# One VectorE copy, six products, one pair of sums and one set of transposes moved or recast in a hybrid encoder block

## The edit

- VectorE copies the turned meta probabilities of attention step 1 (`turned_p(1)`) ahead of the low part of a tile's features (`prep_lo(TILES + 1)`); they stood in the other order.
- On TensorE, blocks 0 and 1 of `outer(PRE - 3, 0)`, six products, are issued ahead of the sums of tile 15 (`suffix(NT - 2)`), and blocks 2 and 3 behind them.
- The sums of tile 16 (`suffix(NT - 1)`) are two fp32r products on the parts `la_hi` and `la_lo` over 128 rows, with a constant whose rows from 32 on are zero, in place of one float32 product over 32 rows. ScalarE makes `la_hi` behind its two copies of turned attention rows, VectorE makes `la_lo` between its two. The fp32r constant is twice as wide and is copied once on GpSimd.
- The turns of the first half of tile 1's h are issued after block 4 of the last output half, not after block 5.

```diff
--- before.py
+++ after.py
@@ -80,7 +80,7 @@
 FILL = 2
 SPLIT_STEPS = (8, 10, 12)
 PARTS_FROM = TILES + 2
-PARTS = range(PARTS_FROM, NT - 1)
+PARTS = range(PARTS_FROM, NT)
 
 UNIT_STEPS = (5, 7, 9, 11, 14, 16)
 
@@ -151,7 +151,8 @@
     sbuf("ring_behind", [P, 16])
     cst = sbuf("cst", [P, HEAD_CST + 4 * P + 2])
     ident, snk, prev_mask = cst[:, 0:P], cst[:, P:P + HEADS], cst[:, P + HEADS:HEAD_CST]
-    later_chunk, fold, later, later_old = (cst[:, HEAD_CST + i * P:HEAD_CST + (i + 1) * P] for i in range(4))
+    later_chunk, fold, later = (cst[:, HEAD_CST + i * P:HEAD_CST + (i + 1) * P] for i in range(3))
+    later_all = cst[:, HEAD_CST + 2 * P:HEAD_CST + 4 * P]
     in_chunk = cst[:, HEAD_CST + 4 * P:HEAD_CST + 4 * P + 2]
     gains = sbuf("gains", [P, 3 * KT])
     g_in, g_mix, g_ffn = (gains[:, KT * i:KT * i + KT] for i in range(3))
@@ -236,7 +237,7 @@
         q_t = [early.enter_context(nc.sbuf_tensor(f"q_t{t}", [P, 2, 4, CHUNK], F32)) for t in range(TILES)]
     kd_hi = [sbuf1(f"kd_hi{i}", [P, KEYW], F32R) for i in range(2)]
     kd_lo = [sbuf1(f"kd_lo{i}", [P, KEYW], F32R) for i in range(2)]
-    later_r = sbuf1("later_r", [P, P], F32R)
+    later_r = sbuf1("later_r", [P, 2 * P], F32R)
     first.close()
 
 
@@ -539,7 +540,7 @@
         for pi in range(TILES + 1):
             x_roots(pi)
         pool.wait_ge(cst_in, 16 * CONSTS)
-        pool.tensor_copy(later_r[:, :], later).then_inc(later_ok, 1)
+        pool.tensor_copy(later_r[:, :], later_all).then_inc(later_ok, 1)
         for pi in range(TILES + 1, TILES + 6):
             x_roots(pi)
         pool.wait_ge(a_v_ok, 1)
@@ -885,6 +886,7 @@
 
         for t in range(TILES):
             turn_mix(t, B[t], att_view)
+        gate_hi(NT - 1)
         split()
         decays(NT - 1)
         split(until=("V2", 3))
@@ -1253,8 +1255,8 @@
         scores(1)
         turned_z(0)
         split(until=("R", 1))
+        turned_p(1)
         prep_lo(TILES + 1)
-        turned_p(1)
         log_gate(0)
         scores(2)
         split(until=("R", 2))
@@ -1314,8 +1316,9 @@
             dve.tensor_tensor(mix_rows(mt_lo, t, part), view(bank), mix_rows(mt_hi, t, part).bitcast(F32),
                               ALU.subtract).then_inc(mt_lo_ok, 1)
 
-        for t in range(TILES):
-            turn_mix(t, B[t], att_view)
+        turn_mix(0, B[0], att_view)
+        gate_lo(NT - 1)
+        turn_mix(1, B[1], att_view)
         split()
         decayed_k(NT - 1)
         split()
@@ -1675,36 +1678,35 @@
                 pe.wait_ge(la_lo_ok, n - PARTS_FROM + 1)
                 if n == PARTS_FROM:
                     pe.wait_ge(later_ok, 1)
-                pe.matmul(SUF[:, 0:KEYW], later_r[:, :], la_hi[:, :], start=True, stop=False)
-                pe.matmul(SUF[:, 0:KEYW], later_r[:, :], la_lo[:, :], start=False, stop=True).then_inc(suf_mm, 1)
+                sums = later_r[:, P:2 * P] if n == NT - 1 else later_r[:, 0:P]
+                pe.matmul(SUF[:, 0:KEYW], sums, la_hi[:, :], start=True, stop=False)
+                pe.matmul(SUF[:, 0:KEYW], sums, la_lo[:, :], start=False, stop=True).then_inc(suf_mm, 1)
                 return
             pe.wait_ge(la_ok, n + 1)
             pe.wait_ge(carry_ok, n - TILES + 1)
-            rows, sums = (OLD, later_old) if n == NT - 1 else (slice(0, P), later)
-
-            pe.matmul(SUF[:, 0:KEYW], sums[rows, :], la[i][rows, :], start=True, stop=True).then_inc(suf_mm, 1)
-
-        def outer(j, g):
-
-            if g == 0:
+            pe.matmul(SUF[:, 0:KEYW], later, la[i][:, :], start=True, stop=True).then_inc(suf_mm, 1)
+
+        def outer(j, g, blocks=range(4)):
+
+            if g == 0 and 0 in blocks:
                 pe.wait_ge(kd_ok, TILES + j + 1)
                 pe.wait_ge(t_lo_ok, j + 1)
                 if j == 0:
                     pe.wait_ge(att_ok, TILES)
                     pe.wait_ge(a_v_ok, 1)
-            i, b = j % 3, j % 2
-            for k in range(4 * g, 4 * g + 4):
+            slot, b = j % 3, j % 2
+            for k in (4 * g + i for i in blocks):
                 out, f = B[4 + k // 2][:, k % 2 * KEYW:k % 2 * KEYW + KEYW], slice(k * P, k * P + P)
                 if j == PRE - 1:
 
-                    e = pe.matmul(out, t_hi[i][OLD_ALL, f], kd_hi[b][OLD_ALL, :], start=False, stop=k % 2 == 1)
+                    e = pe.matmul(out, t_hi[slot][OLD_ALL, f], kd_hi[b][OLD_ALL, :], start=False, stop=k % 2 == 1)
                     if k % 2:
                         e.then_inc(at_mm, 1)
                     continue
 
-                pe.matmul(out, t_hi[i][:, f], kd_hi[b][:, :], start=j == 0 and k % 2 == 0, stop=False)
-                pe.matmul(out, t_hi[i][:, f], kd_lo[b][:, :], start=False, stop=False)
-                e = pe.matmul(out, t_lo[i][:, f], kd_hi[b][:, :], start=False, stop=False)
+                pe.matmul(out, t_hi[slot][:, f], kd_hi[b][:, :], start=j == 0 and k % 2 == 0, stop=False)
+                pe.matmul(out, t_hi[slot][:, f], kd_lo[b][:, :], start=False, stop=False)
+                e = pe.matmul(out, t_lo[slot][:, f], kd_hi[b][:, :], start=False, stop=False)
             if g == 1 and j < PRE - 1:
                 e.then_inc(outer_mm, 1)
 
@@ -1794,8 +1796,9 @@
         for t in range(TILES):
             turn_mix(t, mix_att[t], B[t])
         turn_z(NT - 1)
+        outer(PRE - 3, 0, range(2))
         suffix(NT - 2)
-        outer(PRE - 3, 0)
+        outer(PRE - 3, 0, range(2, 4))
         gate(NT - 1)
         outer(PRE - 3, 1)
         outer(PRE - 2, 0)
@@ -1906,12 +1909,11 @@
             pe.wait_ge(mt_lo_ok, TILES + t + 1)
             for half in range(2):
                 for k in range(4, KT):
-                    if k == 6 and t == TILES - 1:
-                        if half == 0:
-                            turn_h(0, 0)
-                            turn_h(0, 1)
-                        else:
-                            turn_h(1, 0)
+                    if k == 6 and t == TILES - 1 and half == 0:
+                        turn_h(0, 0)
+                        turn_h(0, 1)
+                    if k == 5 and t == TILES - 1 and half == 1:
+                        turn_h(1, 0)
                     if t == 0 and half == 0:
                         ready(("OUT", k))
                     e = out_half(k, t, half)
@@ -2088,7 +2090,7 @@
     after = t[:, None] > t[None, :]
     consts = np.concatenate([(same & after) / TAU, t[:, None] % CHUNK == t[None, :] % CHUNK,
                              (after | (t[:, None] == 0)) / TAU,
-                             ((t[:, None] > t[None, :] % OLD_ROWS) | (t[:, None] == 0)) / TAU,
+                             (((t[:, None] > t[None, :] % OLD_ROWS) | (t[:, None] == 0)) & (t[:, None] < OLD_ROWS)) / TAU,
                              (t[:, None] // CHUNK == np.arange(2)[None, :]) / TAU],
                             1).astype(np.float32)
     meta_consts = np.zeros((P, 4 * META + 4 * HD), np.float32)
```

## The computation

```python
G = jnp.cumsum(log_a..., axis=2)
G_tot = G[:, :, -1]
k_dec = kc * jnp.exp(G_tot[:, :, None] - G)
dS = jnp.einsum('bnthk,bnthv->nbhkv', k_dec, vc)
a_chunk = jnp.exp(G_tot)
S = a_c[..., None] * S + dS_c            # scan over chunks
o_g = jnp.einsum('bnthk,nbhkv->bnthv', qc, S_all)
...
h = h + jnp.concatenate([att, o_g], axis=-1) @ w_out[l]
u = rms_norm(h, ffn_norm_g[l])
h = h + (jax.nn.silu(u @ w_ffn_gate[l]) * (u @ w_ffn_up[l])) @ w_ffn_down[l]
```

## Where the time went without the edit

| what | value |
|---|---|
| median of 3 runs | 396.01 us (395.26 to 396.05) |
| profiled execution | 395.28 us, its span 393.5 us |
| TensorE matmul busy | 381.2 us (97% of the span) |
| VectorE busy | 280.0 us (71%) |
| ScalarE busy | 259.7 us (66%) |
| chain that ended last | 93% TensorE, 2% VectorE, 2% DMA, 1% ScalarE, 1% issue |
| DMA | 72.93 MB, mean 185 GB/s |

### Profiler output for the unedited kernel

How to read it: one execution, slowest core, us unless ns; L and a number is a source line. 1 busy time by engine, 2 the same in 40 slices (tenths; PEclk the granted TensorE clock), 3 DMA queues, 4 the chain that set the end, 5 groups by cost and what they waited for, 6 DMA issues and landing times.

```text
span 393.5 us, 7190 instructions; the slowest of 8 cores (391.9 to 393.5 us)
## 1 busy us (share of the span) xinstructions
PE 381.2 (97%) x2731; PEld 351.5 (89%) x2731; DVE 280.0 (71%) x518; ACT 259.7 (66%) x499; POOL 18.7 (5%) x44
## 2 busy tenths in 40 slices
PE   4999999999999999999999999999999999999994
PEld 2888787899999999989689999999999998888883
DVE  3657956488998999989785787757667676544335
ACT  4779759799998898585566776646474657344214
POOL 0011000023111021000000000000000000000000
PEclk9999999999999999999999999999999999999999
DMA  8999940087665563326443676757645585975002
GB/s 202 312 311 310 331 147 0 2 260 277 213 193 189 208 234 107 146 72 209 152 158 108 214 239 192 245 182 213 207 162 191 180 250 195 272 231 188 0 2 107
DMA packets 21747, 72.93 MB, mean 185 GB/s; under 512 B 2416, under 2 KB 3408, under 8 KB 21712
## 3 DMA queue, kind: packets, MB, share of 16 engines
q1 hardware_dynamic: 21424, 72.07, 56.9%
q10 hardware_dynamic: 288, 0.39, 0.3%
HBM read 71.40 MB, written 1.05 MB: 184 GB/s over the span
## 4 chain that ended last, share of the span: by engine, by line
PE 93%; DVE 2%; DMA 2%; ACT 1%; issue 1%; SPq 0%; DVEq 0%; ACTq 0%
PE bank L1936 10%; PE bank L1934 10%; PE bank L1935 10%; PE bank L1982 5%; PE bank L1981 5%; PE bank L1983 5%; PE bank L1503 4%; PE bank L1505 4%; PE bank L1504 4%; PE bank L1543 4%; PE bank L1544 4%; PE bank L1554 4%; PE bank L1705 3%; PE bank L1707 3%; PE bank L1706 3%; DMA raw<-w_in 2%
## 5 line engine op out<-in xcount | busy, mean ns | idle before, releaser
L1015 DVE SCALAR_TENSOR_TENSOR wl<-raw,gains,wh 128x512 fp32r<-128x512 f32 (+1 forms) x127 | 91.9, 779 | 17.4 <-ACT wh L615 17.2
L615 ACT ACTIVATE wh<-raw,gains 128x512 fp32r<-128x512 f32 (+1 forms) x127 | 85.6, 740 | 18.3 <-DMA raw<-w_gu 7.5
L1934 PE MATMUL bank<-ht_hi,wh 128*128 128x256 f32 x352 | 97.4, 277 | 0.1
L1935 PE MATMUL bank<-ht_lo,wh 128*128 128x256 f32 x352 | 97.2, 276 | 0.0
L1936 PE MATMUL bank<-ht_hi,wl 128*128 128x256 f32 x352 | 97.2, 276 | 0.0
L1934 PEld LDWEIGHTS bank<-ht_hi,wh 128*128 128x128 f32 x352 | 66.1, 188 | 0.5 <-issue 0.5
L1935 PEld LDWEIGHTS bank<-ht_lo,wh 128*128 128x128 f32 x352 | 66.1, 188 | 0.0
L1936 PEld LDWEIGHTS bank<-ht_hi,wl 128*128 128x128 f32 x352 | 66.1, 188 | 0.0
L1013 DVE TENSOR_TENSOR wl<-raw,wh 128x1024 fp32r<-128x1024 f32 x22 | 26.7, 1224 | 21.2 <-ACT wh L613 21.2
L613 ACT ACTIVATE wh<-raw 128x1024 fp32r<-128x1024 f32 x22 | 23.0, 1058 | 25.8 <-PE bank L1983 17.3
L1503 PE MATMUL bank<-kz_hi,p_hi 128*128 128x272 f32 x120 | 35.9, 299 | 0.1
(11 more groups left out here) (253 smaller groups left out, 795.9 us busy)
## 6 DMA issues: line engine op xcount, KB each, us to landing
raw<-w_gu SPq DMA_DIRECT2D x44, 512.0 KB, 5.4
raw<-w_down SPq DMA_DIRECT2D x22, 512.0 KB, 5.0
raw_t<-pre_tok SPq DMA_DIRECT2D x16, 512.0 KB, 5.1
raw_f<-pre_feat SPq DMA_DIRECT2D x15, 512.0 KB, 6.7
raw<-w_in SPq DMA_DIRECT2D x14, 512.0 KB, 9.0
raw<-w_out SPq DMA_DIRECT2D x8, 512.0 KB, 4.2
home<-w_in SPq DMA_DIRECT2D x4, 512.0 KB, 9.7
home<-w_kz SPq DMA_DIRECT2D x4, 272.0 KB, 10.0
```

What stands on the lines that cost most here:

```text
L615: e = act.activation(hi[:, o:o + w], src[:, o:o + w], ACT.Copy, scale=g)
L1015: e = dve.scalar_tensor_tensor(out=lo[:, c], in0=src[:, c], scalar=g, in1=hi[:, c].bitcast(F32), op0=ALU.mult, op1=ALU.subtract)
L1934: pe.matmul(out, w_hi, hi, start=k == 0 and m % 2 == 0, stop=False)
L1935: pe.matmul(out, w_hi, lo, start=False, stop=False)
```

## Expected

The prediction took TensorE, at 97% of the span, to bound the kernel. Gains of 0.42 + 0.35 + 0.38 + 0.00 = 1.15 us took 396.01 to 394.86, say 394.8 us, 80% range 394.1 to 395.7.

## Measured

Change in run time: +0.65%.

| | before | after |
|---|---|---|
| median | 395.84 us (394.9 to 396.05, 6 runs) | 398.54 us (398.02 to 399.11, 6 runs) |
| ratio, after to before | | 1.0065, 95% interval 1.0046 to 1.0084 |
| spans of the 8 cores, profiled execution | 391.9 to 393.5 us | 391.0 to 396.7 us |
| matmul busy, slowest core | 381.2 us | 384.1 us |

The account below looks back on a forecast made before the run.

Parts of the forecast that it names:

- The meta copy ahead of the feature part: Attention step 1's scores on TensorE: the wait for VectorE's pt copy ends, 0.34 us by the row, about 0.42 with queue reaction.
- Six products ahead of the sums of tile 15: TensorE's gap between the turn at 164.79 and tile 15's sums at 165.30: six products fill it, gain 0.35 us.
- the last sums as fp32r parts: Last sums in TensorE's chain: an fp32r pair costs 0.24 us against 0.62 us for the f32 pair, gain 0.38 us.
- The way to a slower end that the forecast named: New copies delay weight splits 0.42 us per engine, h's 0.35 us isn't repaid: 396.8 us; chance of slower 0.06.
- h turned one block sooner: Turns of h on TensorE: about 0.35 us wait there, 0.38 us before the first gate product goes in return; net zero.
- the step that what lies behind the change keeps its length: Behind the four changed places: nothing looks bound by another engine, so the summed 1.15 us comes off the end.
- the 1.15 us forecast: Whole kernel: sum of the four local gains, 0.42 + 0.35 + 0.38 + 0.00 us, taken off 396.01 us.

## Afterwards

### Why the prediction was wrong

**The meta copy ahead of the feature part: right.** Forecast was 0.42 us. TensorE's stretch from the first product of k and z to the first outer product went from 44.60 to 44.19 us, 0.41 us less, and the wait for VectorE's copy is gone from the timeline.

**Six products ahead of the sums of tile 15, and the last sums as fp32r parts: right.** Forecast was 0.35 + 0.38 = 0.73 us. The stretch that holds both went from 100.88 to 100.11 us, 0.77 us less. The two last sums take 0.24 us, as forecast. The way to a slower end that the forecast named, the two new copies delaying the splits of weights (396.8 us), didn't happen: with both copies kept and only the turn of h put back, the kernel took 395.17 us.

**h turned one block sooner: near the forecast of net zero at its own place, but not behind it.** TensorE waits for the sum of h at the turns, and gets back the stop that it had in front of the first gate product. The forecast had 0.35 us for the one and 0.38 us for the other; measured by starts they are 0.32 and 0.28 us, as a product of 512 columns takes 0.23 us of the 0.51 us in front of the gate product in any case. The stretch went from 13.31 to 13.36 us.

**The step that failed: the net zero of the turn of h, and with it the step that what lies behind the change keeps its length.** The forecast said that nothing behind it looks bound by another engine, and took the sum of the local gains for the change of the end. No other engine does bind. But TensorE's own pace behind the root turns (four transposes between the first 72 gate products and the 984 gate and up products that follow) isn't fixed. The products with 256 columns there start every 113.3 ns or every 117.8 ns, at a granted clock of 1.00 and with no wait in either case, and a core keeps the pace that it has behind the root turns for 984 products. At the slower one the stretch to the down projection takes 116.33 us and not 112.0 us. In the kernel before no core of the profiled execution was at the slower one; in the kernel after, 3 of 8 were, and the slowest core sets the time.

**The main cause, with its number: the earlier turn of h.** Alone in the kernel before it made the time 400.13 us against 395.99 us (ratio 1.0101, interval 1.0078 to 1.0125), with the same two paces on its cores. Undone in the kernel after, with the three other parts kept, it left 395.17 us (ratio 0.9983, interval 0.9972 to 0.9993) and all eight cores at 112.0 us in that stretch. Over the profiled executions 15 of 48 cores were at the slower pace with the turn in its new place (5 of 8 more where a stop was put in front of the gate products), and none of 32 without. In the other executions the spans say the same: of ten without the turn no core took over 394.3 us, and in each of four with the turn alone at least one took 397.2 us or more. The 398.54 us are thus three local gains of 1.18 us, and a loss of 4.34 us on at least one core (seen in the trace of one execution, inferred from the core spans in the other five). The difference of the two is 3.2 us; measured were 2.7 us. The rest may be that the slowest core of before is one whose first loads came late, and the long core need not be that one; this is argued and not shown.

**How a turn moved by one block decides over 4.3 us later.** Shown is that the pace changes only where the stream is interrupted: with four idle transposes put in at two more places, four cores went from 117.8 to 113.3 ns at the first of them and three from 113.3 to 117.8 ns at the second. Shown too is that it isn't a fresh draw each time. In front of the root turns lie two pieces (24 and 48 products). With the turn in its new place, cores that ran them slow and then fast were fast behind the root turns (33 of 33), and cores that ran both fast or both slow were slow there (15 of 15); cores alike in these two pieces were also alike at both of the added interruptions. With another arrangement the same pairs lead elsewhere: with a stop of 1.27 us put in front of the gate products both cores that ran slow and slow were fast behind the root turns, and with the turn in its old place every core was fast, whatever it ran before. The missing stop in front of the gate products isn't by itself the reason: with the stop of 1.27 us, 5 of 8 cores were still slow; a stop of just the old length was not run. A mark of the slower pace is shown in the weight loads: one of every three takes 192 ns in place of 188 ns, always that of the same product. What in TensorE keeps the two paces, and why the arrangement of before always led to the fast one, isn't shown; that it is a matter of how weight loads and products meet at the restart is only a guess, though the weight loads' mark fits it.

The Trainium skill, on its page "TensorE: Matmul & The Clock Gate" in the section "Back-to-back issue gap", says that in a stream of weight loads and matmuls the spacing is set by both, and gives N / 2.4 + 2.5 ns for the isolated gap. For 256 columns that formula makes an estimate of 109.2 ns. Both paces, read at a granted clock of 1.00, the level of 2.4 GHz, lie above it, by 4.1 and 8.6 ns, and the slower one comes with longer weight loads; that fits the first statement and doesn't prove it.

**What the kernel could have had.** With the earlier turn of h left out, the change is worth 0.82 us in the median, with an interval of 0.3 to 1.1 us, so the 1.15 us forecast were a little too much. The stages of TensorE give 1.19 us. Where the rest went isn't shown; the stretch of the first loads varies by about 1.5 us among the cores of one execution, which is more than the rest.

### What to carry to other kernels

When TensorE is busy 97% of the time, its pace inside a long unbroken stream is worth more than the gaps around it: 4.4 ns on each of 984 products outweighed the gains of three well-founded local moves. Look at the distance of starts, or at the count of matmuls in windows of equal length, on every core and not on the slowest alone; the share of busy time and the waits are blind to it. And run the parts of a bundle one by one, above all a part whose own sum is zero: the part with nothing to win can still change how a long stream behind it runs.

### What the runs showed of the hardware

- A stream of fp32r products 128 x 256, each with its own weight load, ran at one of two stable paces at a granted clock of 1.00: 113.3 ns and 117.8 ns. Each was held for over 100 us. Which one it is was seen to change only at an interruption (four transposes) or, in the disturbed executions, after a fall of the clock.
- In the slower of the two, one of every three weight loads took 192 ns; in the faster one all took 188 ns.
- The two paces are there in the kernel before as well, only in short pieces: on its cores 0, 1 and 5 the 48 products in front of the root turns ran at 118 ns, on cores 3, 4, 6 and 7 the 24 before those did.
- Products of 512 columns showed no second pace: from the first down product to the last start every core took 59.89 to 59.92 us in all the undisturbed executions (252 products of 512 columns and 24 of 256).
- On a chip whose granted clock fell to 0.81 in this stretch the kernel before took 412 us and not 396 us, and no difference of 1 us or of 4 us between kernels could be read from the times; the first 36 products behind the root turns still told them apart.
